# Softmax denominators of both head groups as products with ones on TensorE, in the bank of the outputs

### Which function is being tuned?

```python
def _fox_prompt(q, k, v, logf):           # group A, per block of 128 queries
    c = jnp.cumsum(logf, axis=1)
    ...
        s = jnp.einsum('bqhd,bkhd->bhqk', qi, k, preferred_element_type=jnp.float32) * scale
        s = s + ci[..., :, None] - c_k[..., None, :]
        s = jnp.where(kpos[None, :] <= qpos[:, None], s, NEG_INF)
        p = jax.nn.softmax(s, axis=-1)
        return jnp.einsum('bhqk,bkhd->bqhd', p, v.astype(jnp.float32))

def _dilated_prompt(q, k, v):             # group B, for (w, d) in (128,1), (512,4), (2048,16)
    ...
        m = s.max(-1)
        p = jnp.exp(s - m[..., None])
        l = p.sum(-1)
        o = jnp.einsum('brnhqk,brnkhd->brnqhd', p, vcat.astype(jnp.float32))
        o = o / l.transpose(0, 1, 2, 4, 3)[..., None]
    ...
    return _combine(outs, lses)           # the branches weighted by their denominators
```

### What was edited?

For every key tile of both groups the products with the values are followed by the same products with a matrix of ones. Outputs go to columns 0 to 255 of the pair's bank `o_ps`, denominators to columns 256 to 511 of the same bank, and only the very first product of a bank starts its accumulation. The sums on GpSimd and VectorE, the buffer `acc`, the bank `x_ps` and their semaphores go. The bank set free makes `S_BANKS` four. The inversion and scaling of a pair stand at step 2 of the next pair in both groups, and in group A they wait for the pair's last product with values, too, before the inversion.

```diff
--- before.py
+++ after.py
@@ -1133,30 +1133,27 @@
 
 
 
-    S_BANKS, P_SLOTS = 3, 6
+    S_BANKS, P_SLOTS = 4, 6
     with Phase(nc, "att", c["ended"]) as ph:
         ka, kb, qa, qb, ql, v = zip(*c["pair"])
         seen = [c["a_masks"]["seen"], ph.sb("seen_b", [P, PAIR_STEPS[-1] * QUART])[:, :]]
         barred = [c["a_masks"]["barred"], ph.sb("barred_b", [P, CLASSES, sum(KEY_BLOCKS[-1][-1])], BF16)[:, :, :]]
         pt = ph.sb("pt", [P, P_SLOTS, QUART])
-        acc = ph.sb("acc", [P, 2, 2, QUART])
         piece_max = ph.sb("piece_max", [P, 2, 2, OWN_T, 4])
         nm = ph.sb("nm", [P, 2, OWN_T, 2])
         rden = ph.sb("rden", [P, OWN])
         s_ps = [ph.ps(f"s{j}", [P, 512]) for j in range(S_BANKS)]
         o_ps = [ph.ps(f"o{j}", [P, 512]) for j in range(2)]
         low_ps = [ph.ps(f"low{j}", [P, 512]) for j in range(2)]
-        x_ps = ph.ps("x", [P, 512])
-        DEN, TURN = slice(0, OWN), slice(0, OWN)
+        TURN = slice(0, OWN)
 
         consts, ones_set = ph.sem("consts"), ph.sem("ones_set")
         low_loaded, loaded = ph.sems("low_loaded", SLOTS), ph.sems("loaded", SLOTS)
         keys_in, high_set = ph.sems("keys_in", SLOTS), ph.sem("high_set")
         scored_low, maxed, reduced = ph.sem("scored_low"), ph.sem("maxed"), ph.sem("reduced")
         m_turned, m_set = ph.sem("m_turned"), ph.sem("m_set")
-        scored, exped, masked, added = ph.sem("scored"), ph.sem("exped"), ph.sem("masked"), ph.sem("added")
-        added_there = ph.sem("added_there")
-        pv, den_done, inverted, o_out = ph.sem("pv"), ph.sem("den_done"), ph.sem("inverted"), ph.sem("o_out")
+        scored, exped, masked = ph.sem("scored"), ph.sem("exped"), ph.sem("masked")
+        pv, inverted, o_out = ph.sem("pv"), ph.sem("inverted"), ph.sem("o_out")
         ends_set, some_set, last_set = ph.sem("ends_set"), ph.sem("some_set"), ph.sem("last_set")
         block = ph.block()
         c["ended"] = ph
@@ -1187,52 +1184,20 @@
         def columns_before(n, s, k):
             return sum(last - first for _keys, _t, (first, last), _of in PARTS[n][s][:k])
 
-        def last_index(n):
-            return 2 * STEP_BASE[n + 1]
-
-        def by_vector(i):
-
-            n, _s = STEPS[i // 2]
-            return i % 2 == 1 and group(n) == 0
-
-        def by_pool(i):
-
-            n, _s = STEPS[i // 2]
-            return i % 2 == 0 and group(n) == 0
-
         def masked_by_vector(i):
 
             n, s = STEPS[i // 2]
             return group(n) == 1 or s < BLOCK // (2 * P)
 
-        sums_vector, sums_pool, masks = [np.cumsum([f(i) for i in range(2 * len(STEPS))]).tolist() for f in
-                                         (by_vector, by_pool, masked_by_vector)]
-
-        def sum_up(eng, i, ready):
-
-            n, s = STEPS[i // 2]
-            to, what = acc[:, n % 2, i % 2, :], pt[:, i % P_SLOTS, :]
-            if s == 0:
-                eng.tensor_copy(to, what).then_inc(ready, 1)
-            else:
-                added_by(eng, i - 2)
-                eng.tensor_tensor(to, what, to, ALU.add).then_inc(ready, 1)
-
-        def den_at(n):
-            return 2 if group(n) == 0 else 1
-
-        def added_by(eng, i):
-
-            if by_vector(i):
-                eng.wait_ge(added_there, sums_vector[i])
-            else:
-                eng.wait_ge(added, sums_pool[i])
+        masks = np.cumsum([masked_by_vector(i) for i in range(2 * len(STEPS))]).tolist()
+
+        def finish_at(n):
+            return 2
 
         def slot_free(eng, i):
 
             if i >= P_SLOTS:
                 eng.wait_ge(pv, (i - P_SLOTS) // 2 + 1)
-                added_by(eng, i - P_SLOTS)
 
         @block.sync
         def _(sp):
@@ -1310,16 +1275,6 @@
         def _(pool):
             for j in range(1, SLOTS):
                 pool.memset(qb[j][HD:HD + 4, :, :].bitcast(F32), 1.0).then_inc(ones_set, 1)
-            pool.wait_ge(ones_set, SLOTS - 1)
-            for S, (n, s) in enumerate(STEPS):
-                for z in range(2):
-                    i = 2 * S + z
-                    if not by_pool(i):
-                        continue
-                    pool.wait_ge(exped, i + 1)
-                    if s == 0 and n >= 2:
-                        pool.wait_ge(den_done, n - 1)
-                    sum_up(pool, i, added)
 
         @block.vector
         def _(dve):
@@ -1358,26 +1313,12 @@
                 dve.tensor_tensor(pt[:, i % P_SLOTS, :], s_ps[i % S_BANKS][:, 0:QUART],
                                   seen[group(n)][:, s * QUART:(s + 1) * QUART], ALU.add).then_inc(masked, 1)
 
-            def add_up(S):
-                n, s = STEPS[S]
-                i = 2 * S + 1
-                dve.wait_ge(exped, i + 1)
-                if s == 0 and n >= 2:
-                    dve.wait_ge(den_done, n - 1)
-                sum_up(dve, i, added_there)
-
             def finish(n):
                 if n >= 1:
                     dve.wait_ge(o_out, n)
-                if group(n) == 0:
-                    dve.wait_ge(den_done, n + 1)
-                    dve.reciprocal(rden[:, :], x_ps[:, DEN]).then_inc(inverted, 1)
-                    dve.wait_ge(inverted, n + 1)
-                    dve.wait_ge(pv, STEP_BASE[n + 1])
-                else:
-                    dve.wait_ge(pv, STEP_BASE[n + 1])
-                    dve.reciprocal(rden[:, :], x_ps[:, DEN]).then_inc(inverted, 1)
-                    dve.wait_ge(inverted, n + 1)
+                dve.wait_ge(pv, STEP_BASE[n + 1])
+                dve.reciprocal(rden[:, :], o_ps[n % 2][:, OWN:2 * OWN]).then_inc(inverted, 1)
+                dve.wait_ge(inverted, n + 1)
                 dve.tensor_tensor(c["o"][:, n, 0:OWN], o_ps[n % 2][:, 0:OWN], rden[:, :], ALU.mult).then_inc(o_out, 1)
 
             for to, what in end_rows(c, 1)[0::2]:
@@ -1391,9 +1332,7 @@
                         largest(*x)
                     if z == 0 and s == PAIR_STEPS[n] - 1 and n + 1 < HEAD_PAIRS:
                         set_max(n + 1)
-                if S >= 1 and by_vector(2 * S - 1):
-                    add_up(S - 1)
-                if s == den_at(n) and n >= 1:
+                if s == finish_at(n) and n >= 1:
                     finish(n - 1)
             finish(HEAD_PAIRS - 1)
 
@@ -1453,30 +1392,16 @@
                     pe.wait_ge(o_out, n - 1)
                 if S == EARLY_VALUES // 2:
                     pe.wait_ge(loaded[0], loads(0))
-                if s == 0 and group(n) == 1:
-                    pe.wait_ge(inverted, n)
                 pe.wait_ge(exped, 2 * S + 2)
                 for k, (_keys, t, *part) in enumerate(PARTS[n][s]):
                     last = s == PAIR_STEPS[n] - 1 and k == len(PARTS[n][s]) - 1
-                    sums = [(o_ps[n % 2], v[slot][:, t, :])] + ([(x_ps, c["ones"][:, 0:2 * HD])] if group(n) == 1 else [])
-                    for to, what in sums:
+                    for at, what in ((0, v[slot][:, t, :]), (OWN, c["ones"][:, 0:2 * HD])):
                         for z in range(2):
-                            out = to[z * HD:(z + 1) * HD, 0:OWN]
+                            out = o_ps[n % 2][z * HD:(z + 1) * HD, at:at + OWN]
                             mm = pe.matmul(queries_of(out, n, part), what[:, z * HD:(z + 1) * HD],
                                            pt[:, (2 * S + z) % P_SLOTS, columns_before(n, s, k):columns_before(n, s, k + 1)],
-                                           start=(s == 0 and t == 0), stop=last)
+                                           start=(s == 0 and t == 0 and at == 0), stop=last, skip_group_check=True)
                 mm.then_inc(pv, 1)
-
-            def denominators(n):
-                for z in range(2):
-                    added_by(pe, last_index(n) - 2 + z)
-                if n + 1 < HEAD_PAIRS:
-                    pe.wait_ge(m_set, n + 1)
-                for z in range(2):
-                    for k in range(2):
-                        mm = pe.matmul(x_ps[z * HD:(z + 1) * HD, DEN], c["ones"][:, 0:HD],
-                                       acc[:, n % 2, z, k * OWN:(k + 1) * OWN], start=(k == 0), stop=(k == 1))
-                mm.then_inc(den_done, 1)
 
             for S, (n, s) in enumerate(STEPS):
                 todo = LOW_PLAN[S]
@@ -1488,8 +1413,6 @@
                         turn_max(n + 1)
                 if S >= 2:
                     values(S - 2)
-                if s == den_at(n) and 1 <= n <= PAIRS:
-                    denominators(n - 1)
             for S in range(len(STEPS) - 2, len(STEPS)):
                 values(S)
 
```

### What did one profiled run look like?

How to read it: one execution, slowest core, us unless ns; L and a number is a source line. 1 busy time by engine, 2 the same in 40 slices (tenths; PEclk the granted TensorE clock), 3 DMA queues, 4 the chain that set the end, 5 groups by cost and what they waited for, 6 DMA issues and landing times.

```text
span 883.0 us, 16432 instructions; the slowest of 8 cores (869.9 to 883.0 us)
## 1 busy us (share of the span) xinstructions
PE 802.5 (91%) x6518; PEld 727.5 (82%) x6518; DVE 522.5 (59%) x1007; ACT 354.6 (40%) x565; POOL 299.4 (34%) x259
## 2 busy tenths in 40 slices
PE   2999998999998988799989999998579999999997
PEld 2989998988898978699965667786368999999997
DVE  4773305576566787753169898675346576775341
ACT  3673213343344334352174554331144545453330
POOL 1775338586455543420033342000000255540000
PEclk9999999999999999899969998899799999999999
DMA  6753587778976865861388334429875345446520
GB/s 163 223 173 74 151 226 223 194 188 244 249 220 203 240 168 138 245 177 47 136 264 244 120 96 112 121 93 323 308 256 225 144 149 186 158 177 238 174 90 26
DMA packets 101981, 158.57 MB, mean 180 GB/s; under 512 B 11932, under 2 KB 82812, under 8 KB 94208
## 3 DMA queue, kind: packets, MB, share of 16 engines
q1 hardware_dynamic: 98832, 149.05, 55.3%
q0 software_dynamic: 3072, 8.46, 4.0%
HBM read 123.62 MB, written 42.21 MB: 188 GB/s over the span
## 4 chain that ended last, share of the span: by engine, by line
PE 26%; DVE 6%; DMA 5%; POOL 5%; issue 4%; ACT 3%; SPq 1%; DVEq 0%; ACTq 0%; POOLq 0%
PE att_o L1465 5%; POOL all_slot_r L1923 5%; PE att_s L1444 3%; DMA all_slot_k_a<-scratch_pages 3%; PE att_s L1445 2%; PE att_low L1422 2%; DVE all_slot_u L1959 2%; PE fin_a L2030 2%; PE fin_a L2028 2%; PE fin_a L2029 2%; DMA all_slot_raw<-in_w_late 2%; PE fin_d L2028 1%; PE fin_d L2030 1%; PE fin_d L2029 1%; PE att_x L1465 1%
## 5 line engine op out<-in xcount | busy, mean ns | idle before, releaser
L992 PE MATMUL proj_z<-proj_w_hi,proj_x_hi_head 128*128 128x256 f32 (+1 forms) x672 | 198.0, 295 | 18.4 <-DVE proj_x_lo_head L729 16.3
L993 PE MATMUL proj_z<-proj_w_lo,proj_x_hi_head 128*128 128x256 f32 (+1 forms) x672 | 191.4, 285 | 0.0
L994 PE MATMUL proj_z<-proj_w_hi,proj_x_lo_head 128*128 128x256 f32 (+1 forms) x672 | 191.0, 284 | 0.0
L992 PEld LDWEIGHTS proj_z<-proj_w_hi,proj_x_hi_head 128*128 128x128 f32 x672 | 129.2, 192 | 23.6 <-issue 18.3
L993 PEld LDWEIGHTS proj_z<-proj_w_lo,proj_x_hi_head 128*128 128x128 f32 x672 | 129.7, 193 | 0.3
L994 PEld LDWEIGHTS proj_z<-proj_w_hi,proj_x_lo_head 128*128 128x128 f32 x672 | 129.2, 192 | 0.0
L609 ACT ACTIVATE all_slot_y<-proj_z,proj_rstd 128x256 f32<-128x256 f32 (+2 forms) x116 | 54.6, 472 | 174.1 <-PE proj_z L994 156.2
L1923 POOL TENSOR_TENSOR all_slot_r<-all_slot_r,fin_rstd 128x264 f32<-128x264 f32 x32 | 52.1, 1646 | 195.4 <-ACT all_slot_r L1902 195.4
L707 POOL TENSOR_TENSOR proj_head_rstd<-proj_head_sum,proj_minus_half 128x4 f32<-128x4 f32 (+2 forms) x68 | 72.4, 1065 | 82.0 <-DVE proj_head_sum L758 80.7
L767 DVE TENSOR_TENSOR all_slot_y<-all_slot_y,proj_head_rstd 128x256 f32<-128x256 f32 (+2 forms) x68 | 42.5, 625 | 63.4 <-POOL proj_head_rstd L707 63.4
L1465 PE MATMUL att_o<-att_pt,all_slot_v 128*64 128x256 f32 (+3 forms) x432 | 59.2, 383 | 0.0
(11 more groups left out here) (323 smaller groups left out, 2328.9 us busy)
## 6 DMA issues: line engine op xcount, KB each, us to landing
all_slot_raw<-in_w_late SPq DMA_DIRECT2D x36, 1024.0 KB, 5.2
proj_w_raw<-in_w_units SPq DMA_DIRECT2D x22, 512.0 KB
scratch_kt<-proj_z_two SPq DMA_DIRECT2D x72, 128.0 KB
all_early_first<-in_x_tiles SPq DMA_DIRECT2D x16, 512.0 KB, 4.5
scratch_pages<-all_early_first SPq DMA_DIRECT2D x32, 256.0 KB
out_v<-all_slot_y SPq DMA_DIRECT2D x52, 128.0 KB
all_slot_ka<-scratch_kt SPq DMA_DIRECT2D x6, 1024.0 KB, 10.5
all_early_first<-in_upto SPq DMA_DIRECT2D x16, 256.0 KB
```

What stands on the lines that cost most here:

```text
L992: pe.matmul(out, hi, w1, start=(k == 0), stop=False)
L993: pe.matmul(out, hi, w2, start=False, stop=False)
L994: mm = pe.matmul(out, lo, w1, start=False, stop=(k == KC - 1))
```

### What were the times without the change?

| | us |
|---|---|
| median of 3 runs | 889.35 (882.03 to 893.17) |
| the profiled execution's own time | 884.8 |
| its span on the slowest core, of 869.9 to 883.0 | 883.0 |
| TensorE busy (products) | 802.5 (91%) |
| VectorE busy | 522.5 (59%) |
| ScalarE busy | 354.6 (40%) |
| GpSimd busy | 299.4 (34%) |

### Faster or slower?

Change in run time: +2.1%.

The changed kernel took 907.58 us (median of 4 runs, 904.05 to 946.04) beside 887.22 us for the kernel before (882.03 to 893.17): a ratio of 1.0206, 95% interval 1.015 to 1.026. In a second session the unaltered changed kernel took 901.36 us (899.90 to 903.14, 6 runs) at a ratio of 1.0124 (1.0084 to 1.0163). So the change costs 1 to 2%. Some executions of every kernel, like the one of 946.04 us, are slow, with cores of one die or both at a lowered clock for much of the span; ratios and means over executions leave these out. In the profiled execution of the first session four of the eight cores ran the last stage at a lowered clock, which that of the second session doesn't show.

The account below looks back on a forecast made before the run. TensorE was taken to bound the attention stage, with VectorE second. Terms +26 (sets), +3 (half clock), -3.4 (pauses), -6.9 (clock), -1 (bank, divisions) were summed to +18, from 889 to about 906 us, range 896 to 917.

Parts of the forecast that it names:

- What bounds the stage: Attention stage, about 440 to 610 us: TensorE sets the pace, busy 91.8 of 96 us; VectorE, busy 80.8, is second.
- What follows the stage: After attention: the 25 us transfer the next stage waits for starts after a late product and shifts with it.
- The price of a set: First group's steps: eight products with ones cost 0.93 us at full clock; 28 added sets make 26 us.
- Three sets at half clock, +3 us: Three steps run in the half-clock stretch from 448 to 460 us, adding about 3 us more.
- Pauses, -3.4 us: TensorE's 3.4 us of waits for VectorE's maxima nearly all go, with longer steps and a freer VectorE.
- The clock, -6.9 us: Attention stage: if the pauses close, clock dips that lost 6.9 us mostly go too; otherwise it ends at 915 us.
- its two dips: TensorE's clock at 0.57 for 4 us after the pause at 480 to 484, and again from 544 to 556 us.
- Bank and later divisions, -1 us: Fourth bank and the second group's later divisions, where TensorE is busy 46.7 of 48 us: about 1 us at most.
- The total: Whole kernel: +18 us, from 889 to about 906 us, just about 2% slower.
- The way to no slowdown: Denser TensorE work keeps the clock full through both groups, 17 us to win; with closed pauses about 891 us.

Follow-up runs that it names:

- the repeat: The changed kernel, unaltered, measured again beside the kernel before in a second session: 901.36 us, ratio 1.0124 (1.0084 to 1.0163).

### Why the prediction held, and where its sum was off

**The main cause.** The changed kernel is slower because it gives TensorE, which sets the pace of the attention stage, 28 more sets of eight products with ones, at 0.85 us each, 24 us in all. A clock nearer to full paid back 9 us of that, and shorter waits about 1 us: the stage went from 166.8 to 181.0 us in the mean of the cores. With 28 of the 32 sets of group A (the four pairs of heads with eight steps) left out again the kernel took 0.989 of the time before; with the 32 sets doubled it took 1.043.

**What bounds the stage: right.** The prediction read it from TensorE's 91.8 busy of 96 us, with VectorE as the second limit. Both show in four kernels. The times are means over executions, as the difference from the kernel before in the same session, in the mean of the eight cores' spans:

| | sums on VectorE and GpSimd | no such sums |
|---|---|---|
| short steps (four sets in group A) | 0 (before) | -8.2 and -8.9 us (28 sets left out, two sessions) |
| long steps (32 sets) | +16.3 us (sums put back, unused) | +14.3 us (changed) |

Without sums the 28 sets cost 23.2 us, almost the full 24. Beside sums they cost 16.3. Taking the sums off is worth 8 to 9 us where steps are short and 2 us where they are long (by the stage alone, 185.0 against 181.0 or 181.6 us, 3 to 4). So most of what the change won back it would have won without the 28 sets, too. The kernel before differs from the other three also in the number of banks and the place of the divisions; with the three banks and the early divisions of group B put back together the stage did not change.

**What follows the stage: right.** The transfer that the next stage waits for was issued at 614.2 us in place of 601.1 us, and TensorE's wait for it (9.3 us, before 10.2 us; on other cores up to 2.3 us shorter) nearly stayed, so a later end of attention is handed on and hardly hidden.

**The price of a set: 10% too high.** It was taken as 0.93 us, from four sets that stood by themselves. Between other products of the same kind a set costs 0.85 us, by the steady step (2.65 us without, 3.50 us with) and by the doubled sets (27.4 us for 32). So 24 us and not 26.

**Three sets at half clock, +3 us: wrong.** They were put in a stretch from 448 to 460 us that had been at a clock of 0.50. In the changed kernel that stretch is at 0.80. The prediction used the slow stretch as a fixed place in time, while it had said of the later ones that denser work would shorten them. It was also one core's: before, the eight cores had 0.50 to 1.00 there.

**Pauses, -3.4 us: too much.** It was to win back nearly all that TensorE waited for VectorE's maxima. In the stage from 462 to 600 us those waits were 4.8 us and became 3.4 us. The two long ones, 1.3 us each, went. In the kernel before each, on every core, stands behind VectorE's wait for the products with ones that add up the last pair's sums, and its inversion and scaling of that pair (on core 2, 0.4 and 2.2 us, with a running sum of 0.9 us ahead). They went, too, where the steps were short and only VectorE was relieved, and came back at 0.9 us with the sums put back beside long steps. So it is mainly the relief of VectorE that closed them. The short ones behind the masked maxima, about ten a core, stayed. By the code that is plausible, as a maximum starts only when its scores are there and TensorE needs the same bank two low products later, however free VectorE is; it was not tested.

**The clock, -6.9 us: the mechanism right for one of its two dips, the size near partly by luck.** The prediction held that the clock falls after such pauses and stays full without them. Low clock cost 16.3 us of the stage before, in the mean of the cores, and 7.7 us after. By part of the stage, from windows of each core (us lost, mean of the cores; the last part begins 15 us ahead of the first masked scores of group B):

| kernel | first 25 us | body of group A | group B and just ahead of it |
|---|---|---|---|
| before | 5.9 | 6.1 | 4.8 |
| changed (second session) | 3.7 (3.7) | 0.0 (0.0) | 3.7 (4.3) |
| 28 sets left out (second session) | 3.9 (3.9) | 0.0 (0.0) | 10.8 (8.6) |
| sums put back beside the sets | 4.2 | 0.6 | 4.7 |

In the body of group A the prediction's mechanism shows. The cores of the kernel before have 16 waits of 1.3 us there, each out of full clock, and within 4 us after 11 of them the mean clock was between 0.51 and 0.72; after five it stayed full. In the changed kernel and in the one with 28 sets left out there is no such wait and no fall on any core. As the second has short steps, the relief of VectorE is enough for this, and denser TensorE work isn't needed. Of the two dips that the prediction added up, from one core, only the one at 484 us (1.7 us lost) is of this kind.

The other, from 544 to 556 us (5.2 us lost), lies where group B begins, after waits of 0.29 and 0.16 us only. In the mean of the cores little was won there (4.8 us lost before, 3.7 and 4.3 after); what the sum needed came from the body of group A on other cores and from the first 25 us. The kernel with 28 sets left out has this dip deeper than before. In it one core had a mean clock of 0.58 over 20 us and another 0.94, and cores of the two kinds took 162.7 to 167.1 and 156.5 to 157.5 us for the stage. Both cores have the same first two waits there, 0.29 and 0.16 us. What decides between the cores, and why this kernel loses more there than the one before, whose steps are as short, was not found.

The Trainium skill, in TensorE: Matmul & The Clock Gate, section "HAM oscillation — how this bites in real kernels", has waits between products as what lowers the clock and a loop that keeps TensorE fed as the cure. The trace agrees in the body of group A (11 falls after 16 waits of 1.3 us, none without them, clock 1.00). At the start of group B it decides nothing, as the cores that differ have the same first waits.

**Bank and later divisions, -1 us: right, if anything too much.** With three banks and the early divisions of group B together the stage took 180.7 us against 181.0 and 181.6. One by one they were not measured.

**The total: near the first figure partly by luck.** The terms add up to +17.7 us, on 889 us thus 907 and not the 906 written. The attention stage grew by 14 us: the sets and the half-clock stretch were priced too high by 2 and 3 us, the gain from pauses too high by 2 and from the clock too low by 2, and the 1 us for the bank and the divisions did not show. The first measurement gave 907.58 us and +20 us, a second one of the same kernel 901.36 us at a ratio of 1.0124, which is +11 us.

The second ratio is below the stage's 14 us because of the metric, the slowest of eight cores. Over the executions of that session the mean of the cores' spans went from 876.9 to 891.2 us, 14.3 more, but the slowest core from 888.7 to 899.6, 11.0 more, as the cores lie 24 us apart before and 17 us after.

The rest of the first figure comes from a lowered clock. On four cores of the profiled execution TensorE had a clock of 0.81 for 120 us of the last stage and did 885 products where another core did 973, 11 us worth, and the two slowest cores are among them. In the two others that enter the ratio, the slowest core was also one of a pair at a mean clock of 0.94. None of the six executions in the second session has such a core, nor any of the four with doubled sets. That the change doesn't cause it is likely, not shown: in one of seven executions between the two sessions the kernel before also had two cores at 0.92, but why every execution of the first session had them was not found.

**The way to no slowdown** that the prediction named, a full clock through both groups worth 17 us, came halfway: 8.6 us. Its 891 us doesn't follow from its own terms, though: 26 - 3.4 - 17 - 1 on 889 us gives 894.

### What carries over to other kernels?

Moving reductions from idle or half-busy engines to the engine that bounds the stage is paid in full, product by product; price it by one steady step with and one without (here 0.85 us for eight 128x64 by 256 products), not by a set that stands alone.

Such a change does two things, and they are to be priced apart. Here the relief of VectorE was worth 8 to 9 us by itself, through the clock above all, and the 28 sets 23 us. Look for what stands ahead of a short wait of the bounding engine on the engine it waits for: here a sum, a wait and a division ahead of one maximum held TensorE for 1.3 us, and the clock fell after 11 of 16 such waits.

Before a difference of 2% is laid to a change, look at the clock core by core in the stages that the change doesn't touch. Here 11 us of four cores' time came from there. Where the metric is the slowest core, look at the mean of the cores, too.

### What did the runs show of the hardware?

- After 11 of 16 waits of TensorE of 1.3 us, each in a stretch at full clock, the granted clock fell to a mean of 0.51 to 0.72 over the next 4 us, and on two cores stayed at about 0.50 for 12 us. Where these waits were gone, no core's clock fell in that part of the stage.
- Cores that run the same program differ by up to 10 us in a 160 us stage almost by TensorE's clock alone: 156.5 us at a mean clock of 0.96, 167.1 us at 0.89.
- In one execution four cores, 2 to 5, held a granted clock of 0.81 in every 10 us from 680 to 820 us of dense products, between the two levels of 0.5 and 1.0. The Trainium skill, in TensorE: Matmul & The Clock Gate, section "Seeing it yourself", tells of a limiter that takes a whole die to 13/16 of full speed (0.8125) once three of its cores run dense products. The number agrees. The condition doesn't quite: all eight cores ran the same dense products, two of each die fell, and in the profiled executions of the repeat and of the doubled products none did.
- Products into one half of a PSUM bank for the outputs and the other half for the denominators, in turn, ran without any pause that shows between them: groups of four start 0.43 to 0.48 us apart.
